# Hybrid decoder step: the cached sequences' key, opening and value work moved one tile later against the prompt tiles

**Profiler page.** One profiled execution on the slowest core, in us unless ns is written; L12 is line 12 of the kernel. 1 busy time (PEld: TensorE's weight loads), 2 busy tenths in 40 slices (PEclk: granted clock), 3 DMA queues, 4 the chain that ended last, 5 costly groups with the idle time before them and its releaser, 6 DMA issues.

```text
span 2020.6 us, 31636 instructions
## 1 busy us (share of the span) xinstructions
PE 1876.1 (93%) x9659; PEld 1164.6 (58%) x9659; DVE 1500.3 (74%) x3141; ACT 633.4 (31%) x1508; POOL 234.9 (12%) x428
## 2 busy tenths in 40 slices
PE   7999999999999999987798999999999999999976
PEld 4445555544545455554576766677776766677732
DVE  3688877777787787776648877888869877788762
ACT  2333333434454455453443122122211222122200
POOL 1000122211111111120140000000000000000121
PEclk9999999999999999998899999999999999999988
DMA  7455566645444434555527655565555555555573
GB/s 245 137 170 157 187 215 203 193 155 163 160 138 156 153 122 138 188 192 170 177 96 270 198 188 162 174 197 187 173 174 182 193 188 164 181 193 178 204 248 130
DMA packets 177053, 358.64 MB, mean 177 GB/s; under 512 B 21312, under 2 KB 38448, under 8 KB 176896
## 3 DMA queue, kind: packets, MB, share of 16 engines
q1 hardware_dynamic: 141312, 237.04, 36.3%
q0 software_dynamic: 35584, 119.68, 18.0%
HBM read 324.55 MB, written 32.08 MB: 176 GB/s over the span
## 4 chain that ended last, share of the span: by engine, by line
PE 75%; DVE 15%; ACT 5%; issue 2%; DMA 2%; SPq 1%; POOL 0%; DVEq 0%; ACTq 0%; POOLq 0%
PE PS L780 21%; PE PT L429 17%; PE PS L883 9%; PE PS L489 5%; PE PD L547 5%; PE PO L513 4%; DVE sc L1462 3%; PE PT L498 3%; DVE Kt L1457 3%; PE PS L929 2%; ACT Pr L1075 2%; PE PS L682 1%; DVE negm L1478 1%; DVE Pr L1509 1%; DMA Kt<-in_cache_k_dram 1%
## 5 line engine op out<-in xcount | busy, mean ns | idle before, releaser
L429 PE MATMUL PT<-W,xT 128*128 128x512 f32 x960 | 431.8, 598 | 1.4 <-ACT xT L1038 1.4
L1457 DVE TENSOR_TENSOR Kt<-Kt,qb 128x1024 f32<-128x1024 f32 x256 | 311.8, 1218 | 61.3 <-DMA Kt<-in_cache_k_dram 61.0
L1462 DVE TENSOR_REDUCE sc<-Kt 128x16 f32<-128x1024 f32 x256 | 312.1, 1219 | 8.0
L780 PE MATMUL PS<-W,normw 128*128 128x256 f32 x1024 | 305.7, 380 | 0.0
L429 PEld LDWEIGHTS PT<-W,xT 128*128 128x128 f32 x960 | 177.3, 192 | 191.8 <-issue 189.7
L883 PE MATMUL PS<-region 128*128 128x512 f32 x512 | 232.3, 598 | 5.2 <-ACT region L1334 4.1
L780 PEld LDWEIGHTS PS<-W,normw 128*128 128x128 f32 x1024 | 195.4, 191 | 26.8
L1075 ACT ACTIVATE Pr<-PS,negm 128x512 f32<-128x512 f32 (+7 forms) x192 | 165.3, 865 | 125.6 <-DVE negm L1476 104.5
L780 PE MATMUL PS<-W,xbuf 128*128 128x256 f32 x512 | 154.5, 384 | 3.1 <-ACT normw L1311 3.1
L489 PE MATMUL PS<-region,Q 64*128 64x512 f32 (+3 forms) x640 | 147.6, 572 | 9.0 <-ACT Pr L1075 9.0
L1981 POOL DMA_DIRECT2D Vt<-in_cache_v_dram x192 | 103.5, 539 | 429.2 <-PE PD L547 393.8
(11 more groups left out here) (380 smaller groups left out, 2424.7 us busy)
## 6 DMA issues: line engine op xcount, KB each, us to landing
Kt<-in_cache_k_dram SPq DMA_DIRECT2D x512, 256.0 KB, 3.0
Vt<-in_cache_v_dram POOLq DMA_DIRECT2D x192, 256.0 KB, 3.9
Vt<-in_cache_v_dram SPq DMA_DIRECT2D x132, 256.0 KB, 3.6
PTs<-in_cache_v_dram SPq DMA_DIRECT2D x64, 256.0 KB, 4.4
W<-in_w_in_dram SPq DMA_DIRECT2D x4, 2048.0 KB, 19.2
xT_scratch<-xT POOLq DMA_DIRECT2D x16, 512.0 KB, 4.4
W<-in_w_in_dram POOLq DMA_DIRECT2D x4, 2048.0 KB, 11.0
Pr<-in_cache_v_dram SPq DMA_DIRECT2D x32, 256.0 KB, 4.4
```

The costliest lines, as they stand in the source:

```text
L429: mm = pe.matmul(Pj, xT[:, c, :], W[:, b, c, :], start=(c == 0), stop=(c == DC - 1))
L780: mm = pe.matmul(PS[:, BANK[b], a], rowsx, W[:, b, c, a], start=(c == 0 and a.start == 0), stop=(c == DC - 1), skip_group_check=True)
L1457: link(ve.tensor_tensor(kp, kp, qb[:, :].unsqueeze(1).to_broadcast([P, 2, G]), ALU.mult))
L1462: ve.tensor_reduce(sc[:, g % 2, bass.ds(r16, 2), :].rearrange("p a c -> p (a c)"), kp.rearrange("p a (c d) -> p (a c) d", d=64), X, ALU.ad ...
```

**Starting point.**

- time, median of 3 runs: 2024.84 us (2020.49 to 2036.44)
- profiled execution, own time: 2022.25 us
- its span: 2020.6 us
- TensorE matmul busy: 1876.1 us, 93% of the span
- VectorE busy: 1500.3 us, 74%
- ScalarE busy: 633.4 us, 31%
- mean rate of the DMA queues: 177 GB/s
- chain that ended last: PE 75%, DVE 15%, ACT 5%, DMA 2%, issue 2%
- key product (L1457), 256 times: 1218 ns each
- key sum (L1462), 256 times: 1219 ns each

**Reference program.**

```python
xn = rms_norm(h, norm_w)
rq, rf, ri, rg, aq, ak, av, ag = split(xn @ w_in, 8)          # 1024 -> 8 x 512
# recurrent heads: S_t = diag(f_t) S_(t-1) + (1 - f_t) i_t^T ; o_t = S_t^T q_t
y_rec = rms_norm(o_rec) * silu(rg)
# differential attention, causal: (softmax(Q1 K1^T) - lam * softmax(Q2 K2^T)) V
y_att = rms_norm(o_att) * silu(ag)
out = rms_norm(h + concat(y_rec, y_att) @ w_out) 
# prompt: no past, 2064 rows; samples: 8 sequences, one row, past = cache_k/cache_v[page_table]
```

**Patch.** The cached sequences' work is shifted by one tile. Tile 16 of the sequences (the first in phase B) has its keys in the attention tail and at the start of the first B tile, which then also does the eight key slots of the next tile. Openings now come in the attention tail and in the tiles 3, 7, 11 and 15, and the last B tile has no keys: it opens sequence 8 and does seven of its sixteen value quads. Four half projections of the first B tile stand in the attention tail. Sequence 8's values go into eleven places instead of ten, the value buffer, key buffer and second value ring first. Four of the other quads lie between the quarters of the last output projection. The core of the diff:

```diff
+ORDER_T = "K0 V0 V1 Q K1 K2 K3 V2 V3 K4 V4 V5 K5 V6 V7 K6 K7".split()
...
+KT0 = NT + 1
+TAILS = 11
...
-        tail_place = [W[:, n, 4 * u:4 * u + 4, :].rearrange("p (a c) n -> p a c n", a=2) for n in (1, 0, 3, 2) for u in range(2)] + [Vt, Kt]
+        ring2 = [PTs[:, 0], PTs[:, 1], kX, gwX]
+        tail_place = [[Vt[:, 0, 0], Vt[:, 0, 1], Vt[:, 1, 0], Vt[:, 1, 1]], [Kt[:, 0, 0], Kt[:, 0, 1], Kt[:, 1, 0], Kt[:, 1, 1]], ring2]
+        tail_place += [[W[:, n, 4 * u + j, :] for j in range(4)] for n in (1, 0, 3, 2) for u in range(2)]
...
                 project_half(n, 0, 1)
                 d_max_spread(k)
-                if n == 0:
-                    sample_state(0)
-                else:
-                    pe.wait_ge(s_upd, after(n, ONE_ON))
+                pe.wait_ge(s_upd, after(n, ONE_ON))
                 project_half(n, 3, 0)
                 d_combine(k)
-                if n == 0:
-                    sample_state(1)
                 project_half(n, 3, 1)
-                if n == 0:
-                    sample_state(2)
                 d_open(k)
-                value_quad(n + NT, 0, k)
+                value_quad(n + KT0, 0, k)
                 pe.wait_ge(d_row, k - 3)
+
+            def first_front():
+
+                project_half(0, 3, 0)
+                d_combine(4)
+                d_open(4)
+                value_quad(NT, 0, 4)
+                meta_state()
+                project_half(0, 3, 1)
+                value_quad(NT, 2, 4)
+                sample_state(0)
+                pe.wait_ge(d_row, 1)
 
...
-            def b_tile(t, g, first=False):
-
-                it = t + NT
+            def b_tile(t):
+
+                it = t + KT0
+                g = it // 4
                 n = t
+                first, final = t == 0, t == NT - 1
+                opening = it % 4 == 0
                 if not first:
                     pe.wait_ge(h_add, after(t - 1, ONE_ON))
-                if t % 4 == 0:
+                if first:
+                    first_front()
+                elif opening:
                     opening_front(n, g)
                 else:
                     project(n, (1, 0))
                     pe.wait_ge(ys_ev, 1)
                 qk_transposes(n)
                 if first:
-                    sample_state(3)
+                    sample_state(1)
+                    pe.wait_ge(d_sub, 1)
                 project_half(n, 2, 0)
                 if first:
-                    sample_state(4)
+                    sample_state(2)
                 project_half(n, 2, 1)
+                if first:
+                    value_quad(NT, 4, 4)
+                    sample_state(3)
+                    value_quad(NT, 6, 4)
                 pe.wait_ge(qT_ev, n + 1)
...
-                    if first and l < 3:
-                        sample_state(5 + l)
-                    if first and l == 4:
+                    if first and l < 4:
+                        sample_state(4 + l)
+                    if first and l == 5:
                         sample_out()
-                    if l in (1, 4, 7):
+                    if first:
+                        if l >= 4:
+                            value_quad(it, 2 * (l - 4), g)
+                    elif final:
+                        if l in (1, 2, 3):
+                            value_quad(it, 2 * l, g)
+                        elif l >= 5:
+                            value_quad(it + 1, 2 * (l - 5), g)
+                    elif l in (1, 4, 7):
                         value_quad(it, {1: 2, 4: 4, 7: 6}[l], g)
                 pe.wait_ge(x_lev, after(8 * t + 8, ONE_ON))
                 for h in range(H):
                     pe.wait_ge(ys_made, 1)
                     pe.transpose(PT[:, 1, 0:P], yS, ident[:, :]).then_inc(sy_mm, 1)
...
+            for b in range(5):
+                n = NB + b
+                fill_pw(("tl", b))
+                pe.wait_ge(tl_exp, (1, 1, 2, 2, 3)[b])
+                if b < 4:
+                    for u in range(4):
+                        mm = pe.transpose(Pw[:, u * P:(u + 1) * P], Ptl[:, b * G + u * P:b * G + (u + 1) * P], ident[:, :])
+                else:
+                    mm = pe.transpose(Pw[0:16, 0:P], Ptl[:, KEYS:KEYS + 16], ident[:, :])
+                mm.then_inc(pw_full, 1)
+                if b == 0:
+                    project_half(0, 1, 0)
+                    pe.wait_ge(o_copied, NT)
+                else:
+                    tail_values(b - 1)
+                    if b == 1:
+                        project_half(0, 1, 1)
+                    elif b == 2:
+                        d_max(4)
+                    else:
+                        project_half(0, 0, b - 3)
+            tail_values(4)
+            d_max_spread(4)
+            fill_pw(("tc", 0))
+            pe.wait_ge(tl_o, 1)
+            for h in range(H):
+                rows = slice(32 * h, 32 * h + RS)
+                mm = pe.matmul(Pw[rows, 0:P], sel2[rows, :], tlo[rows, :], start=True, stop=True)
+            mm.then_inc(pw_full, 1)
+            fill_pw(("sk", 0))
+            pe.wait_ge(s_keys, 1)
...
-            d_max(8)
-            d_max_spread(8)
-            d_combine(8)
-            d_open(8)
-            value_quad(2 * NT, 0, 8)
-            value_quad(2 * NT, 2, 8)
-            d_sum(8)
-            value_quad(2 * NT, 4, 8)
-            value_quad(2 * NT, 6, 8)
-            pe.wait_ge(d_row, 5)
-            pe.wait_ge(d_lread, 5)
+            value_quad(2 * NT + 1, 6, 8)
             pe.wait_ge(ya_load, 16 * NT)
             y_transposes(NT - 1)
             pe.wait_ge(h_add, after(NT - 1, ONE_ON))
             for quarter in range(4):
                 out_quarter(NT - 1, quarter)
+                value_quad(2 * NT + 2, 2 * quarter, 8)
             pe.wait_ge(a_cp, after(8 * NT, ONE_ON))
             sample_quarters(yTS, 0)
-            for it in range(2 * NT + 1, 2 * NT + 4):
-                for s in range(0, SLOTS, 2):
-                    value_quad(it, s, 8)
+            for s in range(0, SLOTS, 2):
+                value_quad(2 * NT + 3, s, 8)
             pe.wait_ge(d_om, 8)
             combine(PT[:, 1, :], NS - 1).then_inc(d_cmb, 1)
...
-            d_exponent(8)
-            stage_p(2 * NT, 8)
+            for t in range(NT):
+                b_tile(t)
+            stage_p(2 * NT + 2, 8)
             yT_out(NT - 1)
+            stage_p(2 * NT + 3, 8)
             square_h(NT - 1)
-            for it in range(2 * NT + 1, 2 * NT + 4):
...
             ve.wait_ge(tl_full, 1)
             link(ve.tensor_reduce(tl[:, 0:1], PS[:, :, :], XY, ALU.max, negate=True))
             link(ve.tensor_reduce(tl[:, 1:2], Pj[:, 0:16], X, ALU.max, negate=True))
             ve.tensor_tensor(tl[:, 0:1], tl[:, 0:1], tl[:, 1:2], ALU.min).then_inc(tl_max, 1)
+            d_max(4)
             norm_a(NT - 1)
+            d_close(4)
+            d_max_all(4)
...
             ve.wait_ge(pv_done, NB + 5)
             ve.tensor_scalar(tlo, PO[:, 0:P], tl[:, 7:8], None, ALU.mult).then_inc(tl_o, 1)
+            ve.wait_ge(k_st, 32 + 16 * NT)
+            ve.wait_ge(proj, 1)
+            ve.tensor_copy(U[:, G:D], PS[:, 1, :]).then_inc(k_ev, 1)
+            new_query(4)
+            key_slot(NT, 0, 4)
+            d_close_out(4)
+            d_sum(4)
+            key_slot(NT, 1, 4)
...
-            def b_tile(t, g, first=False):
-
-                it = t + NT
+            def b_tile(t):
+
+                it = t + KT0
+                g = it // 4
                 n = t
-                opening = t % 4 == 0
-                if opening:
-                    d_max(g)
-                    new_query(g)
-                    key_slot(it, 0, g)
-                    d_max_all(g)
-                    d_close(g)
-                else:
-                    key_slot(it, 0, g)
-                if not first:
-                    head_norm(t)
-                if opening:
-                    d_subtract(g)
-                    d_close_out(g)
+                first, final = t == 0, t == NT - 1
+                opening = it % 4 == 0
+
+                def slot(s):
+                    if not final:
+                        key_slot(it, s, g)
+
                 if first:
+                    key_slot(NT, 2, 4)
+                    key_slot(NT, 3, 4)
                     ve.wait_ge(pv_done, NB + 5)
                     ve.wait_ge(v_st, 32 + 16 * NT)
-                    ve.wait_ge(k_st, 32 + 16 * NT)
-                ve.wait_ge(proj, 4 * n + 1)
-                ve.tensor_copy(U[:, G:D], PS[:, 1, :]).then_inc(k_ev, 1)
-                if opening:
-                    d_sum(g)
-                key_slot(it, 1, g)
-                key_slot(it, 2, g)
-                link(ve.memset(QQ, 1.0))
-                if not opening:
-                    key_slot(it, 3, g)
-                gate(n)
-                if opening:
-                    d_weights(g)
-                if first:
+                    link(ve.memset(QQ, 1.0))
+                    gate(n)
```

(220 more changed lines are left out.)

63 lines of the change are left out of this document (14 added, 49 removed).

**Effect.** The kernel now needs 1.3% more time.

The changed kernel takes 2051.74 us (median of 4 runs, 2049.48 to 2057.2) against 2024.57 us of the kernel before in the same comparison: a ratio of 1.0132 (95% interval 1.0107 to 1.0156), 27 us slower. The profiled execution took 2049.48 us with a span of 2047.9 us.

What follows compares the result with a forecast made beforehand. TensorE was taken to set the pace in the sixteen phase B tiles, with gains only at the edges where it waits: 17 us at the end plus 2 at the start, 19 in sum, from 2025 to 2006 us, 8 in 10 between 1991 and 2020.

Steps and rivals of the forecast that it cites:

- the start: Attention tail and first phase B tile: 2 us of gain expected, between 8 lost and 8 won.
- The end: Last 121.0 us, TensorE idle for 36: 17 us net gain expected.
- the stall of the last tile: Last B tile, an 8.63 us wait for Kt: without keys about 8 us of idle go away.
- the opening of sequence 8: After the last tile, TensorE busy 2.48 of 10 us: it moves into the last tile.
- the wait for its last value pages: At the output projection near the end: the 4.80 us wait should vanish.
- a hole for the head norm: Behind the last tile: head norm about 8 us, leaving a hole of its own; end gain 17 us net.
- the stretch behind it: From the last tile to the kernel's end: falls from 70 us to about 50.
- moving work among them: Middle phase B tiles, paced by TensorE: moving key slots or value quads between them buys nothing.
- The closing stretch from the tmpD step on: Kernel's last 16.5 us, from the 1.38 us tmpD step: stays as it was.
- Key slots: Start: VectorE gets sixteen instead of eight, about 2.4 us each, five between the first tile's levels.
- the four half projections: Moved into the attention tail, where TensorE was said to have 6 us of idle in 20.
- the path to "slower": First tile: key loads cannot keep up, ten slots wait 4 us more each, costing 40 us: 2048 us; chance 0.05.

**Why the prediction was wrong.**

**The outcome and its main cause.** 2006 us was forecast, 2051.74 us was measured. The change crowds two tiles of the cached sequences' pages, keys and values, into one queue that SyncE works off in order, and into the one stretch of the kernel where TensorE waits for them. Values stood behind keys that waited for slots not yet done, and keys stood behind value loads and reads of page numbers. Loading only these values through GpSimd's queue, with the same bytes, matmuls and key slots, brought the kernel from 2051.74 to 2026.03 us; VectorE's wait for keys in the stretch fell from 26.2 to 3.8 us. Of the 46.5 us that the start had lost, this gave 26.4 back.

That run also took the reads of the values' page numbers out of SyncE's queue and put the output weights behind the values, so no run prices the order of keys and values alone. Parts were changed alone: with fixed page numbers in the two tiles, so without these reads, the kernel took 2035.29 us (16 less); with two key slots done earlier, so that the loads behind them were freed earlier, 2043.28 us (8 less); with the output weights held back 2044.44 us (7 less). These gains overlap.

**The end was right.** The prediction took the stall of the last tile, the opening of sequence 8 and the wait for its last value pages out of the end, and a hole for the head norm in: 17 us net. Measured from the end of the first B tile on, the kernel gained 19.5 us (933.6 to 914.1), and 19 to 23 us in five of the six variants of the changed kernel. By the state product that closes each tile, the last tile went from 65.3 to 61.4 us and the stretch behind it from 71.6 to 54.7, forecast as 2 and 20 us of gain with 5 given back; the head norm, put at 8 us, took 12. The fourteen tiles between went from 796.8 to 798.0 us, so moving work among them bought nothing, as forecast. The closing stretch from the tmpD step on stayed at 16.6 us.

**The start was the failing step.** It was put at 2 us of gain, between 8 lost and 8 won; it lost 46.5 us (98.6 to 145.1). Three terms of it were wrong:

- *Key slots were priced by VectorE's arithmetic*, 2.4 us each, five of them between the levels. The arithmetic is as priced, but it was not the pace. With the arithmetic of the sixteen slots narrowed to an eighth the kernel took 2042.8 us, 9 less, and the wait for keys rose to 37.1 us. A slot could come no faster than its pages, and the prediction named the queue ("key pages queue behind value pages that wait for quads") without giving it a price.
- *The reads of page numbers had no term.* Four of them lie between 1039 and 1074 us, about 5 us each on the chain. With fixed page numbers in the two tiles the kernel took 2035.29 us, 16 less. One such read is two loads from the page table and a row of register operations; in the changed kernel's trace, durations as min/median/max ns:

```profile
L2188 SPq TENSOR_LOAD <-in_page_table_dram_ptr x96: 827/1354/3864, 29.8 to 1905.3; - x96
L2188 SPq TENSOR_LOAD <-in_page_table_dram x96: 873/889/3006, 32.1 to 1906.8; - x96
```

- *The attention tail did not hide the four half projections.* Its 6 us of idle in 20 were counted on; the tail itself, 988.4 to 1008.2 us, had 4.4. The tail grew from 19.8 to 36.1 us, 16.3 us, and the four halves in it took 16.1 us: 5.1 us for the first, at a granted clock of 0.72 from 999 to 1005 us, and 3.65 us for each of the others. TensorE's idle time in the tail did not shrink (4.4 us before, 6.1 after): the tail's chain runs through TensorE, and work put between its steps is added to it. The halves had stood in the front of the first tile, so most of the 16.3 us are moved and not added; but the front, which had 13.8 us less of them to do at 3.46 us each, grew by 10.9 us with the waits for pages. This is read from the traces; no run put the halves back.

**What became of the path to "slower".** The prediction named it: keys that cannot keep up in the first tile, ten slots that wait 4 us more each, 2048 us. That was the measured outcome within 4 us, with a chance of 0.05. The mechanism was nearly right, but that its sum came so close is in part luck: the stretch has eight further key slots and not ten, and the wait did not spread over them. It stood in front of a few, 14.7 us ahead of the first levels, and 20 us of value waits and the longer tail came beside it. The evidence was in the trace of the kernel before: its last tile waits 8.63 us for Kt, and the chain ahead of that wait is SyncE reading page numbers and issuing loads, and the prediction spent that row on the end alone.

**A second, smaller cause.** Of the value waits, 9.5 us belong to the last quad of the first tile, whose pages share the DMA engines with 4 MB of output weights: with the weights held back the wait was 1.0 us and the kernel took 2044.44 us. In the kernel before, the weights came at the same point of the tile (issued at 1076 and 1081 us), but no value load was issued between 1065 and 1089 us.

**Two issuing engines.** The output weights, issued by GpSimd, stretched a load of SyncE's: TensorE waited 9.5 us for it beside them and 1.0 us without. And 25.7 us came back in the run in which GpSimd issued the values, and neither values nor keys stood behind the waits of the other. In "DMA: Bandwidth & Descriptors", section "Issuing engines are not separate DMA queues", the Trainium skill states that loads started by different engines run on the same 16 DMA engines, and that starting them from several engines saves only the sequencer's time, usually little. The weights agree with the first half. That it is usually little does not hold here, with 25.7 us: the time that SyncE's queue was spared includes its waits and the reads of page numbers, though 7 of the 25.7 us may come from the weights' later place.

**What stays open.** With the values on GpSimd's queue the start is still 20 us longer than before (118.7 against 98.6): 16.3 in the tail, 11.0 in the levels, less 7.2 in the front. In the levels there are two key slots more (4.9 us) and a value wait of 6.4 us; these were not tested one by one. No run set the granted clock of TensorE apart either: its mean in the front and in the levels was 0.93 and 0.88 before, 0.75 and 0.70 in the changed kernel, 0.90 and 0.78 with the values on GpSimd's queue. Of the 13.5 us by which TensorE's busy time in the start grew in the changed kernel, four more value quads make 6.4 by the trace; most of the other 7 is, by estimate, the lower clock.

**What to carry to other kernels.**

When work moves from a stretch that is bound by compute to a short one that has idle time, price its supply there, not only its arithmetic: how many loads stand in one in-order queue, what each of them waits for, and what the queue does between them (here reads of page numbers, about 5 us each). Two streams that wait for different consumers hold each other up in one such queue when both run close to their consumers. Idle time inside a chain of short dependent steps may not be room for long work: here each piece put there was added to the chain.

**What the runs showed of the hardware.**

The stretch that waited for pages was not short of DMA rate: the changed kernel moved 202 GB/s from 992 to 1135 us, and 401 GB/s in the ten microseconds from 1120 us; with the values on the other queue it was 215 GB/s from 992 to 1109 us. But a 256 KB page, which lands within 3 to 5 us by the medians of the cached pages' loads, took 15 us when two loads of 2 MB were under way beside it. And leaving out the keys and value loads of one of the two tiles gave back less (18 us) than loading the values through a second queue with all the work in place (25.7 us).
